# Norm statistics with tokens on the partitions, first panels of a stage interleaved in pairs, and two moved steps in attention and key scores

## The edit

Four things change. Sums of squares: three one-column matmuls per feature block, with the squares as weights and ones as the moving column, put the sum of each token on its own partition (128 x 3); root and reciprocal work on that tile, the root straight from PSUM with scale and bias, and `spread_rstd` (three 128-column matmuls against the identity) brings the result back to all partitions in PSUM, where `hf` reads it. `project_pair` feeds the first two panels of the stages `ccx`, `o` and `pq` block by block in turn; in `ccx` VectorE splits panel 1 after the modulation. `turn_probs` puts a head's transposes between the high and the low part of the projection, and ScalarE takes the next head's exponentials after its copy of the transposed probabilities. The `pq` loop is unrolled on PE and ACT, each panel's key scores run at least one panel later, and the last ones run after the first panel of the next stage. The code is cut to its core.

```diff
         transpose = lambda out, in_: nc.tensor.transpose(out, in_, ident[:, :])
 
-        def panel(l, i, s, out, rhs_hi, rhs_lo, n, arriving=None, first=0):
+        def panel(l, i, s, out, rhs_hi, rhs_lo, n, first=0, between=None):
 
             rhs = lambda r, kk: r[:, kk * T + first:kk * T + first + n]
             pe.wait_ge(hi_ready[s], split_at(l, i, s))
             for kk in range(KT):
-                if arriving:
-                    pe.wait_ge(arriving[0], arriving[1] + kk + 1)
                 w_hi = col(col(split_hi, s % 2, D), kk, P)
                 mm(out, w_hi, rhs(rhs_hi, kk), start=(kk == 0), stop=False)
                 mm(out, w_hi, rhs(rhs_lo, kk), start=False, stop=False)
+            if between:
+                between()
             pe.wait_ge(lo_ready[s], split_at(l, i, s))
             for kk in range(KT):
                 w_lo = col(col(split_lo, s % 2, D), kk, P)
                 last = mm(out, w_lo, rhs(rhs_hi, kk), start=False, stop=(kk == KT - 1))
             last.then_inc(panel_used[s % 2], 1)
 
-        def project(l, local, s, rhs_hi, rhs_lo, n=T, arriving=None):
+        def project(l, local, s, rhs_hi, rhs_lo, between=None):
             pe.wait_ge(bank_free[s], l * PROJ + local + 1)
-            panel(l, local, s, bank[s][:, 0:n], rhs_hi, rhs_lo, n, arriving)
-
-        def stage(l, name, rhs_hi, rhs_lo, n=T, arriving=None):
+            panel(l, local, s, bank[s][:, 0:T], rhs_hi, rhs_lo, T, between=between)
+
+        def project_pair(l, local, rhs_hi, rhs_lo, arriving):
+
+            for s in range(2):
+                pe.wait_ge(bank_free[s], l * PROJ + local + 1)
+                pe.wait_ge(hi_ready[s], split_at(l, local, s))
+            for kk in range(KT):
+                pe.wait_ge(arriving[0], arriving[1] + kk + 1)
+                for s in range(2):
+                    w_hi = col(col(split_hi, s, D), kk, P)
+                    mm(bank[s][:, 0:T], w_hi, col(rhs_hi, kk), start=(kk == 0), stop=False)
+                    mm(bank[s][:, 0:T], w_hi, col(rhs_lo, kk), start=False, stop=False)
+            for s in range(2):
+                pe.wait_ge(lo_ready[s], split_at(l, local, s))
+                for kk in range(KT):
+                    last = mm(bank[s][:, 0:T], col(col(split_lo, s, D), kk, P), col(rhs_hi, kk), start=False,
+                              stop=(kk == KT - 1))
+                last.then_inc(panel_used[s], 1)
+
+        def stage(l, name, rhs_hi, rhs_lo, arriving=None):
+            first = 0
+            if arriving:
+                first = 1
+                project_pair(l, FIRST[name], rhs_hi, rhs_lo, arriving)
+                for s in range(2, SLOTS):
+                    project(l, FIRST[name], s, rhs_hi, rhs_lo)
             carry(pe)
-            with pe.Fori(0, COUNT[name]) as i:
+            with pe.Fori(first, COUNT[name]) as i:
                 for s in range(SLOTS):
-                    project(l, i + FIRST[name], s, rhs_hi, rhs_lo, n, arriving if s == 0 else None)
+                    project(l, i + FIRST[name], s, rhs_hi, rhs_lo)
 
         def add_squares(n, kk, b):
 
+            if kk == 0:
+                mm(bank[b][:, 0:TT], ident[:, :], stats[:, 2 * TT:3 * TT], start=True, stop=False)
             pe.wait_ge(squares, (n - 1) * KT + kk + 1)
-            last = mm(bank[b][:, 0:T], ones[:, :], col(sq, kk), start=(kk == 0), stop=(kk == KT - 1))
+            for t in range(TT):
+                last = mm(bank[b][:, t:t + 1], col(sq, kk)[:, t * P:(t + 1) * P], ones[:, 0:1], start=False,
+                          stop=(kk == KT - 1 and t == TT - 1))
             if kk == KT - 1:
                 last.then_inc(sums, 1)
+
+        def spread_rstd(n, b):
+
+            pe.wait_ge(rstd_col, n)
+            for t in range(TT):
+                last = mm(bank[b][:, t * P:(t + 1) * P], stats[:, TT + t:TT + t + 1].broadcast_to([P, P]), ident[:, :],
+                          start=True, stop=True)
+            last.then_inc(rstd_ready, 1)
 
...
                 if h == 0:
                     pe.wait_ge(uhi_ready, (l + 1) * KT)
                     pe.wait_ge(ulo_ready, (l + 1) * KT + 2)
-                project(l, FIRST["conv_out"] + h // SLOTS, h % SLOTS, u_hi, u_lo)
                 pr, pt, vh = col(prob, h % 2, SCORES), col(prob_t, h % 2, SCORES), col(v, h)
-                pe.wait_ge(prob_ready, l * HEADS + h + 1)
-                if h >= 1:
-                    pe.wait_ge(o_lo, l * HEADS + h)
-                for kt in range(3):
-                    for j in range(2):
-                        c0 = kt * TS + j * P
-                        transpose(bank[6 + c0 // 512][:, c0 % 512:c0 % 512 + P],
-                                  pr[:, TP + j * KEYS + kt * P:TP + j * KEYS + (kt + 1) * P])
-                transpose(bank[7][:, TS:TS + P], pr[:, 0:TP]).then_inc(pt_ready, 1)
+
+                def turn_probs():
+                    pe.wait_ge(prob_ready, l * HEADS + h + 1)
+                    if h >= 1:
+                        pe.wait_ge(o_lo, l * HEADS + h)
+                    for kt in range(3):
+                        for j in range(2):
+                            c0 = kt * TS + j * P
+                            transpose(bank[6 + c0 // 512][:, c0 % 512:c0 % 512 + P],
+                                      pr[:, TP + j * KEYS + kt * P:TP + j * KEYS + (kt + 1) * P])
+                    transpose(bank[7][:, TS:TS + P], pr[:, 0:TP]).then_inc(pt_ready, 1)
+
+                project(l, FIRST["conv_out"] + h // SLOTS, h % SLOTS, u_hi, u_lo, between=turn_probs)
                 pe.wait_ge(pt_act, l * HEADS + h + 1)
                 pe.wait_ge(pt_dve, l * HEADS + h + 1)
                 mm(bank[6][:, 0:TP], vh[:, 0:P], pt[:, 3 * TS:3 * TS + TP], start=True, stop=True)
...
             pe.wait_ge(y2_lo, (l + 1) * 8)
             stage(l, "four_out", f_hi, f_lo)
 
-            for n in range(KT):
-                project(l, FIRST["o"] + n // SLOTS, n % SLOTS, u_hi, u_lo,
-                        arriving=(mlo_ready, l * KT) if n == 0 else None)
-                if n >= 2:
-                    add_squares(2 * l + 2, n - 2, 4)
+            project_pair(l, FIRST["o"], u_hi, u_lo, (mlo_ready, l * KT))
+            for n in range(2, KT):
+                project(l, FIRST["o"] + n // SLOTS, n % SLOTS, u_hi, u_lo)
+                add_squares(2 * l + 2, n - 2, 4)
             for n in (KT - 2, KT - 1):
                 add_squares(2 * l + 2, n, 4)
+            spread_rstd(2 * l + 2, 4)
             pe.wait_ge(sub_loaded, (l + 1) * 16)
 
             carry(pe)
 
+
+            def scores_u(i, s, first=False):
+                if not first:
+                    pe.wait_ge(gelu_ready, l * NK + (i - FIRST["peer"]) * SLOTS + s - 1)
+                panel(l, i, s, bank[s % 2][:, 0:TD], h_hi, h_lo, TD, first=TP)
 
             def keys(i, s):
                 n = (l * COUNT["pq"] + i) * SLOTS + s
...
                 pe.wait_ge(sc_ready, n + 1)
                 for t in range(TT):
                     last = mm(col(bank[4 + s], t, NK), col(col(pq, s), t, P),
-                              subk[:, bass.ds((i * SLOTS + s) * NK, NK)], start=True, stop=True)
+                              col(subk, i * SLOTS + s, NK), start=True, stop=True)
                 last.then_inc(keys_done, 1)
 
-            with pe.Fori(0, COUNT["pq"]) as i:
-                for s in range(SLOTS):
-                    project(l, i + FIRST["pq"], s, h_hi, h_lo,
-                            arriving=(hlo_ready, l * 16 + 8) if s == 0 else None)
-                    if s:
-                        keys(i, s - 1)
-                keys(i, SLOTS - 1)
-
+            project_pair(l, FIRST["pq"], h_hi, h_lo, (hlo_ready, l * 16 + 8))
+            for p in range(2, COUNT["pq"] * SLOTS):
+                project(l, FIRST["pq"] + p // SLOTS, p % SLOTS, h_hi, h_lo)
+                if p == 2:
+                    keys(0, 0)
+                keys((p - 1) // SLOTS, (p - 1) % SLOTS)
+            scores_u(FIRST["peer"], 0, first=True)
+            keys(COUNT["pq"] - 1, SLOTS - 1)
 
             pe.wait_ge(htmp_ready, l + 1)
             pe.wait_ge(sc_ready, (l + 1) * COUNT["pq"] * SLOTS + 4)
             for kk in range(KT):
                 last = transpose(col(bank[6 + kk // 4], kk % 4, P), col(htmp, kk, P))
             last.then_inc(h0_tr, 1)
-
-            def scores_u(i, s, first=False):
-                if not first:
-                    pe.wait_ge(gelu_ready, l * NK + (i - FIRST["peer"]) * SLOTS + s - 1)
-                panel(l, i, s, bank[s % 2][:, 0:TD], h_hi, h_lo, TD, first=TP)
 
             def build_gates(chunk, turn, u):
 
...
-        def root_of(n):
+        def root_of(n, b):
             nc.scalar.activation(warm[:, :], ones[:, 0:1], ACT.Sqrt)
-            act.wait_ge(mean_sq, n)
-            nc.scalar.activation(ms[:, :], ms[:, :], ACT.Sqrt).then_inc(root, 1)
+            act.wait_ge(sums, n)
+            nc.scalar.activation(stats[:, 0:TT], bank[b][:, 0:TT], ACT.Sqrt, scale=1.0 / D,
```

(101 more changed lines are left out.)

## What the kernel has to compute

```python
def trunk_layer(x, mod, lp, attend):
    shift1, scale1, gate1, shift2, scale2, gate2 = mod
    h = modulate(rmsnorm(x, g_mix), shift1, scale1)          # x * rsqrt(mean(x*x) + eps) * g, then * (1+scale) + shift
    z = h @ w_in                                              # 1024 x 10240
    cb, cc, cx, q, k, v, f, gl = jnp.split(z, IN_SPLITS, axis=-1)
    y_conv = (cb * short_conv(cc * cx, conv_w)) @ w_conv_out
    y_att = attend(q, k, v) @ w_attn_out                      # 8 heads of 128
    y_four = fourier_mix(f) @ w_four_out
    merged = g[:, :, 0] * y_conv + g[:, :, 1] * y_att + g[:, :, 2] * y_four
    x = x + gate1 * (merged @ w_o)
    h = modulate(rmsnorm(x, g_ffn), shift2, scale2)
    x = x + gate2 * peer_ffn(h, w_pq, sub_keys, peer_u, peer_v)  # q = h @ w_pq; scores = q . sub_keys; top-k; 16384 experts
    return x, k, v
```

## Baseline

| | us |
|---|---|
| Median of 3 runs | 3349.71 (3348.9 to 3353.64) |
| Profiled execution, its own time | 3352.39 |
| Profiled execution, span of the core | 3350.6 |
| PE busy | 3165.1 (94%) |
| PE weight loads busy | 2941.8 (88%) |
| DVE busy | 2296.6 (69%) |
| ACT busy | 994.6 (30%) |
| POOL busy | 1184.4 (35%) |

### One profiled run, no edit

The page is one execution under the profiler, slowest core; times in us unless marked ns, Lnnn a source line. Parts: engine busy times, 40 slices in busy tenths (PEclk is TensorE's granted clock), DMA queues, the critical chain, the costliest instruction groups (busy, mean ns, idle before and its releaser), DMA issues.

```text
span 3350.6 us, 61030 instructions
## 1 busy us (share of the span) xinstructions
PE 3165.1 (94%) x20516; PEld 2941.8 (88%) x20516; DVE 2296.6 (69%) x4117; ACT 994.6 (30%) x1823; POOL 1184.4 (35%) x819
## 2 busy tenths in 40 slices
PE   4999989899999999999989998998999999999998
PEld 3999979798999999987879998797989999998877
DVE  7398553489988568976245885336899875699661
ACT  3324432345533221111033343233454322211110
POOL 0333312258810344343013332133687013433330
PEclk7999999899999999999989999998999999999999
DMA  5377522234753899899635773132358349998993
GB/s 224 130 248 252 182 67 88 95 109 161 279 191 113 333 367 346 312 377 417 254 128 175 250 253 122 40 132 78 133 184 316 116 174 354 362 332 313 409 417 125
DMA packets 172890, 750.52 MB, mean 224 GB/s; under 512 B 19056, under 2 KB 23536, under 8 KB 138992
## 3 DMA queue, kind: packets, MB, share of 16 engines
q1 hardware_dynamic: 128304, 467.98, 40.0%
q0 software_dynamic: 36864, 268.45, 20.6%
q10 hardware_dynamic: 7616, 12.85, 1.1%
HBM read 745.53 MB, written 3.67 MB: 224 GB/s over the span
## 4 chain that ended last, share of the span: by engine, by line
PE 84%; issue 4%; DVE 4%; POOL 3%; ACT 2%; DMA 2%; ACTq 0%; DVEq 0%; SPq 0%; POOLq 0%
PE bank L708 26%; PE bank L521 16%; PE bank L516 16%; PE bank L517 16%; PE bank L700 6%; POOL split_lo L386 2%; DMA raw<-panels 1%; PE bank L611 1%; ACT split_hi L381 1%; PE bank L632 1%; DVE h_lo L1168 1%; PE bank L665 1%; PE bank L537 0%; DVE split_lo L386 0%; PE bank L506 0%
## 5 line engine op out<-in xcount | busy, mean ns | idle before, releaser
L516 PE MATMUL bank<-h_hi,split_hi 128*128 128x256 f32 (+1 forms) x3712 | 1092.8, 315 | 68.7 <-DVE h_lo L1168 62.5
L517 PE MATMUL bank<-h_lo,split_hi 128*128 128x256 f32 (+1 forms) x3712 | 1067.0, 308 | 0.0
L386 POOL TENSOR_TENSOR split_lo<-raw,split_hi 128x1024 fp32r<-128x1024 f32 x254 | 671.2, 2646 | 1021.6 <-ACT split_hi L381 1020.1
L708 PE MATMUL bank<-act_t,raw 128*128 (+1 forms) x4096 | 929.3, 382 | 6.8 <-DVE act_t L1575 2.6
L381 ACT ACTIVATE split_hi<-raw 128x1024 fp32r<-128x1024 f32 x512 | 542.9, 1061 | 1233.5 <-PE bank L521 994.0
L708 PEld LDWEIGHTS bank<-act_t,raw 128*128 128x128 f32 x4096 | 765.1, 191 | 131.5 <-issue 34.7
L516 PEld LDWEIGHTS bank<-h_hi,split_hi 128*128 128x128 f32 x3712 | 711.3, 192 | 90.3 <-DVE h_lo L1168 78.9
L517 PEld LDWEIGHTS bank<-h_lo,split_hi 128*128 128x128 f32 x3712 | 712.5, 192 | 1.5
L386 DVE TENSOR_TENSOR split_lo<-raw,split_hi 128x1024 fp32r<-128x1024 f32 x258 | 321.6, 1247 | 466.0 <-ACT split_hi L381 465.4
L521 PE MATMUL bank<-h_hi,split_lo 128*128 128x256 f32 (+1 forms) x3712 | 617.2, 308 | 18.6 <-POOL split_lo L386 18.6
L521 PEld LDWEIGHTS bank<-h_hi,split_lo 128*128 128x128 f32 x3712 | 560.4, 191 | 24.4 <-POOL split_lo L386 24.4
(11 more groups left out here) (173 smaller groups left out, 2419.1 us busy)
## 6 DMA issues: line engine op xcount, KB each, us to landing
raw<-panels SPq DMA_DIRECT2D x768, 512.0 KB, 4.2
mod_raw<-mod_panels SPq DMA_DIRECT2D x96, 512.0 KB, 4.3
raw<-mod_panels SPq DMA_DIRECT2D x16, 512.0 KB, 5.4
bias<-bias_in ACTq DMA_DIRECT2D x16, 256.0 KB, 2.6
rowbuf<-rows,row_ring POOLq DMA_INDIRECT x256, 8.7
silu_c<-c_in SPq DMA_DIRECT2D x3, 1024.0 KB, 5.4
dft<-dft_in ACTq DMA_DIRECT2D x2, 1152.0 KB, 5.8
subk<-sub_keys ACTq DMA_DIRECT2D x2, 1024.0 KB, 5.7
```

The lines of the kernel that those rows point to most:

```text
L386: eng.tensor_tensor(col(split_lo, s % 2, D), col(raw, slot, D), col(split_hi, s % 2, D).bitcast(F32), ALU.subtract).then_inc(lo_ready[s], 1)
L516: mm(out, w_hi, rhs(rhs_hi, kk), start=(kk == 0), stop=False)
L517: mm(out, w_hi, rhs(rhs_lo, kk), start=False, stop=False)
L708: m = mm(col(bank[4 + kk // 2], kk % 2, TD), col(col(raw, s, D), kk, P), act_t[:, bass.ds(act_at * TD, TD)], start=False, stop=last and kk ...
```

## Measured

Change in run time: -1.2%.

| | before | after |
|---|---|---|
| Median, four runs each | 3350.69 us | 3311.23 us |
| Range of the runs | 3348.90 to 3353.64 us | 3309.94 to 3313.29 us |
| Span of the profiled execution | 3350.6 us | 3309.4 us |
| Mean granted clock of TensorE | 0.981 | 0.990 |

The ratio is 0.9882, with a 95% interval of 0.9865 to 0.9899: 39.5 us less.

What follows compares the result with a forecast made beforehand. TensorE was taken to bound the kernel nearly everywhere. Norms 11, pairs 10 and 7, attention 13 and keys 8 us sum to 49 us; less 3 us given back, 3304 us was predicted, 8 times in 10 between 3291 and 3321 us.

Steps and rivals of the forecast that it cites:

- norm statistics: Five norms: reciprocal on three columns nearly vanishes, spreading back costs an estimated 1.2 us; about 1.5 us gained for each norm.
- head loop: Attention: the 22.4 us wait for transposed probabilities over 16 heads gets eight low matmuls; VectorE's softmax chain partly limits; 13 us.
- the pairs in the norm stages: Second panel's sixteen high matmuls move into gaps between blocks, at the lower clock level; 2.5 us in each of four stages, 10 us.
- `o` stages: Two o stages: the 3.0 us wait for the last block gets other work before it; 3.5 us each, 7 us.
- Moving VectorE's split behind the modulation: At each of two layer starts, a panel's split of 1.52 us no longer precedes the first matmul; 1.5 to 2 us each.
- exponentials that come later and delay a panel's split: Attention: the later exponentials delay a split; counted within the 13 us, with no size of its own.
- The key scores one panel later: Keys: the eight waits for the copied query, 8.9 us, go, with a little issue time; 8 us.
- The 3 us taken off for first scores that reach VectorE's top-k later: Expert stages: little given back since they follow PE; 3 us taken off for the first scores reaching top-k later.
- The way to the other side: Unrolled code and a VectorE chain that cannot follow in attention add stalls greater than all gains: 3360 us; slower, chance 0.03.

## Afterwards

### Why the prediction was right in the sum and wrong in several of its parts

The kernel became 39.5 us faster (ratio 0.9882, interval 0.9865 to 0.9899); the forecast was 3304 us with a range of 3291 to 3321 us, and the measured 3311.23 us lies in it. Direction and size were right. Of the terms, two were too large by a factor of two or more (norm statistics, head loop) and one too small (the pairs in the norm stages); they partly cancelled. That the sum came out within 8 us is therefore in part luck.

**The main cause of the gain: feeding the first two panels of a stage side by side.** With the pairs alone undone the kernel took 3335.3 us (ratio to before 0.9950 instead of 0.9882), and the span was 19.9 us longer, half of the gain. The forecast gave them 17 us, 2.5 us in each of four norm stages and 3.5 us in each of two `o` stages. Measured were 4.3, 3.0, 3.6 and 3.7 us in the norm stages and 3.1 and 2.9 us in the `o` stages. The term for the norm stages was too small because it reckoned that both panels would run at the lower level of the clock to the end. They did not. With the second panel in the gaps TensorE had little idle time, and 4.7 us after the stage's first matmul its matmuls went from 0.53 to 0.34 us; with one panel they were still at 0.52 us and reached 0.33 us 12 us after the first. The granted clock over the stretch was 0.81 instead of 0.65. Matmuls put into the same gaps that do nothing useful shortened the stretch from 16.1 (layer 1) and 16.5 us (layer 2) to 14.8 us, and the real second panel to 12.4 us: by this measure about 1.5 us are the clock and 2.4 us the work that is done early. In the `o` stages the matmuls ran at 0.34 us, the higher level, as forecast; the pair gained 4.7 and 4.5 us there and lost 1.56 us each time by a later start, since it needs both panels split.

**The norm statistics: wrong.** The step was that shrinking the reciprocal from 384 to 3 columns leaves 1.5 us in each of five norms, with the spreading back estimated at 1.2 us. With the statistics of before put back, the stretches around the norms were longer by 1.1 us at each layer's start and by 0.7 and 0.6 us in the middles, and the last one was 0.5 us shorter: 3 us in all, where 7.5 us had been forecast. The whole time does not resolve it (3315.7 us, ratio 0.9893, interval 0.9876 to 0.9909). Two prices were missed, and a low clock made both larger. A block's sum is six instructions of one column instead of two of 384. In the last norm they started every 0.11 us for the first 3 us, 0.67 us a block, and kept pace with VectorE and ScalarE, which deliver one every 0.65 us. Then the granted clock fell from 1.00 to 0.51, although PE had not been idle, and they started every 0.21 us, 1.28 us a block; the 384-column sums, which began at the same place behind 1.47 us of idle time instead of 1.34 us, kept 1.00 to the end. So the sums took 7.56 us instead of 5.46 us. At the start of layer 2 they were as much longer (7.4 against 5.0 us, granted clock 0.50 in the second half), but there ScalarE began its root only 2.3 us after them. The spreading then met the same low clock (0.50): its three matmuls, six instructions, took 1.65 us, and VectorE stood still for 1.74 us between reciprocal and `hf`, where 1.2 us had been estimated. A narrow moving side did not make a matmul cheap when its weights were new each time: one column took 0.11 us and 384 columns 0.32 us at the same granted clock, and the weight loads filled the 0.11 us (3.04 of 3.04 us busy). The fall is no accident of one run: at the start of layer 2 and in the last norm, in each of the six kernels run here with one-column sums, the clock fell 1 to 4 us after the first of them, and the sums took 6.9 to 9.1 us; in the kernel before and in the one with its statistics put back it stayed at 1.00 and they took 5.46 us each time. Why it falls under them is open. Moving VectorE's split behind the modulation was forecast right: what is left of the gain at the layers' starts after the pairs and the statistics is 1.2 and 2.4 us, against 1.5 to 2 us each.

**The head loop: wrong, and this is where most of the missing gain went.** The step counted on 13 us out of a wait of 22.4 us behind the transposes of the probabilities and named VectorE's softmax chain as the limit that comes next. The wait did fall, to 4.8 us, but the two loops became shorter by only 2.7 and 2.6 us (75.9 and 75.8 to 73.2 us), and undoing that part alone gave 3319.2 us, with loops 3.2 and 3.1 us longer. VectorE's chain does become a limit, but the change itself made it longer: the three normalising operations of a head, 22.5 us over all 16 heads before, take 37.2 us. The groups of the kernel before and of the kernel after (line, engine, operation, count, busy us, mean ns, idle before):

```profile
L1315 DVE TENSOR_SCALAR prob<-prob,softm 128x384 f32<-128x384 f32 (+1 forms) x48 | 22.5, 522 | 0.6
```

```profile
L1357 DVE TENSOR_SCALAR prob<-prob,softm 128x384 f32<-128x384 f32 (+1 forms) x48 | 37.2, 829 | 0.6
```

Operations, shapes and operands are the same. What differs is GpSimd. It works in order: every second head it waits for a panel's high part, splits the panel and then masks the bias. In the kernel before, one mask stood behind the split and the next ran 7 us later (timelines of VectorE and GpSimd there):

```profile
436.80 2.10 DVE L1315 TENSOR_SCALAR prob<-prob,softm 128x128 f32<-128x128 f32 x3
```

```profile
434.75 2.36 POOL L386 TENSOR_TENSOR split_lo<-raw,split_hi 128x1024 fp32r<-128x1024 f32 x1 [8.74 <-ACT split_hi L381]
437.06 1.30 POOL L1067 TENSOR_TENSOR bias<-bias,mask 128x512 f32<-128x512 f32 x1
```

There the normalisation ended 0.5 us after the mask. In the kernel after the split waits longer (13.8 us instead of 8.7 us), both masks are due by then and run back to back, 2.66 us, and VectorE stands in its normalisation for 4.20 us instead of 2.10 us, in three heads of each layer. With the masks moved to a place where VectorE stood still, nothing left out, these operations take 24.7 us, both loops 67.0 us and the kernel 3300.8 us (ratio 0.9843, interval 0.9827 to 0.9860). With the masks left out altogether the loops take the same 67.0 us. So 6.2 us a layer, 12.4 us in all, were lost to the masks beside the normalisation, which is the 2.1 us of each of six heads, and the loop would otherwise have gained 17.7 us. The forecast had named another loss, exponentials that come later and delay a panel's split. It did not cost these 12.4 us, as the order was the same in both kernels with the loop of 67.0 us. It is real all the same: with the masks on VectorE the exponentials are 16% and the splits' high parts on ScalarE 10% of the chain that ended last in the first layer's loop. What it costs was not measured alone.

The Trainium skill, page "SBUF — State Buffer", section "SBUF: two separate sides", says that VectorE and GpSimd share one pair of ports as an exclusive lock, held for a whole instruction and not divided; section "Who interferes with whom" of the same page adds that `tensor_scalar` can take it in its two-port modes. The trace agrees: the three operations take 0.95 us with GpSimd idle, 2.12 us with a split beside them and 4.20 us with a split and two masks. The 384-column ones take 0.42 us beside an idle GpSimd and 1.41 to 1.47 us when they meet one of its operations. The operations that read PSUM never ran beside GpSimd in these heads, so nothing here shows how they would fare.

**The key scores one panel later: about right.** Forecast 8 us. From the first matmul of `pq` to the first gate matmul the change saved 8.85 and 8.41 us, and with the pairs undone 3.6 and 3.7 us of that came back, which leaves 5.2 and 4.7 us a layer, 9.9 us. It was not run alone; this is the remainder. The wait for the copied query (8.9 us) is gone, and with it some issue time of the loop.

**The 3 us taken off for first scores that reach VectorE's top-k later: not seen.** The expert stretches together came out 0.5 us shorter, not longer. What was lost beside the terms above is another thing: the Fourier stage of layer 2 took 39.6 us instead of 37.9 us. The granted clock fell there. In the first 3.5 us of that stage it was 0.66, where it was 1.00 in layer 1 of the same kernel (PE, PEld, VectorE, ScalarE, GpSimd, then PEclk):

```profile
473.80:477.30 3.50, 3.50 (x8) 1.60 (x9) 0.00 (x0) 0.60 (x1) 0.00 (x0) 1.00 0.41 150
2098.97:2102.50 3.53, 3.53 (x6) 1.60 (x7) 0.00 (x0) 0.60 (x1) 0.00 (x0) 0.66 0.49 149
```

It is so in every kernel run here: where this stretch is 1.7 us longer, its first 3.5 us have a granted clock of 0.51 to 0.66, elsewhere 1.00. It falls in layer 1 with the masks left out and in layer 2 with the pairs undone, so it goes with no part of the change that these runs single out.

The way to the other side that the forecast named, new stalls greater than all gains and a time of 3360 us, was half seen: VectorE's stall came, but its 12.4 us were less than the 17.7 us that the same loop would have gained without it.

### What to carry to other kernels

When an operation moves so that another engine's queue shifts, look at what now runs side by side, not only at what waits: the three operations here kept their form and cost 15 us more in total because two GpSimd operations were pushed under them. Where a stage starts block by block, give TensorE a second panel at once: it fills the gaps, and the fuller engine also gets its higher clock level back earlier. Do not price a matmul by its moving columns when each brings new weights: here one column cost a third of 384, and three such matmuls replaced one. Look at the granted clock under them too: it fell under the one-column sums and not under the wide ones.

### What the runs showed of the hardware that was not expected

- VectorE's `tensor_scalar` from SBUF to SBUF: three operations took 0.95 us alone, 2.12 us beside one GpSimd operation, 4.20 us beside three.
- Matmuls without use, in gaps of about 0.3 us, raised the granted clock over the first two panels of `pq` from 0.64 to 0.83 (layer 1) and from 0.62 to 0.81 (layer 2) and shortened them by 1.3 and 1.7 us.
- One-column fp32 matmuls, each with new weights, started every 0.11 us at a granted clock of 1.00 and every 0.21 us at 0.51; 384-column ones every 0.32 us at 1.00.
- Under 48 such one-column instructions back to back the granted clock fell from 1.00 to 0.50 within 1 to 4 us, with PE busy all the time, in 12 of 12 cases in six kernels; under 16 of 384 columns, at the same places, it stayed at 1.00 in 4 of 4.
- A granted clock of 0.51 to 0.66 over the first 3.5 us of the Fourier stage made that stage 1.7 us longer, in one layer of some kernels.
- At the start of layer 2 the first paired matmul began at 1680.38 us, 2.2 us after its block was ready at 1678.2 us, with no wait that the profile explains. It cost nothing that shows: the stretch to the third panel was 10.3 us instead of 12.4 us, since the blocks had queued up.
